# Hybrid decoder layer on eight cores: the five engine queues laid out by a list scheduler instead of in recorded order

### What is the reference?

```python
x = x + 0.5 * swiglu(rms_norm(x, ffn1_norm), w_gate1, w_up1, w_down1)   # (silu(h@g) * (h@u)) @ d
h = rms_norm(x, mix_norm)
q, k, v, u, gate_b, gate_c = split(h @ w_in)
attn = sliding_window_sink_attention(q, k, v, sinks, rel_bias_table)    # window 128, T5 bias, sinks
conv = gate_b * causal_short_conv(gate_c * u, conv_w)                   # depthwise, width 3
x = x + concat(rms_norm(attn), rms_norm(conv)) @ w_out
x = x + 0.5 * swiglu(rms_norm(x, ffn2_norm), w_gate2, w_up2, w_down2)
out = rms_norm(x, final_norm)
```

### What does the change do?

Operations are recorded as before, with the same instructions, tiles and banks, and each keeps a list of the operations that must precede it (on PSUM banks, readers on different engines now also keep their recorded order). Recording runs each operation's function against a Gauge, which gives it an assumed duration. Then `arrange` plays the five queues: a queue that comes free takes, among operations whose predecessors will be done within 150 ns, the one of lowest rank. The rank is the recorded number in the first of 12 passes and the latest allowed start, from the pass before, in the others; an operation that needs another ScalarE table is ranked 3000 later. The pass with the shortest assumed span is kept, and `emit` writes each queue in that order, with its waits. Semaphore counts follow the new order. The program order of the operations that share a buffer is kept.

```diff
-class Res:
-    __slots__ = ("w", "r")
+class Gauge:
...
+    def put(self, step, tail):
+        self.busy += step
+        self.tail = tail
+        self.n += 1
+        return self
+
+    def matmul(self, out, lhsT=None, rhs=None, start=None, stop=None, skip_group_check=None):
+        cols = 1
+        for s in rhs.shape[1:]:
+            cols *= s
+        step = max(cols / 2.4 + 2.5, 40.0 if cols > 8 else 30.0)
+        if lhsT.shape[0] == 64:
+            step *= 0.52
+        return self.put(step, 195.0)
+
+    def activation(self, out=None, in_=None, func=None, scale=None, bias=None, accum_out=None):
+        cols = 1
+        for s in in_.shape[1:]:
+            cols *= s
+        took = (170.0 if in_.space == self.psum else 200.0) + cols / 1.2
+        took += 93.0 if bias is not None else 0.0
+        took += 200.0 if accum_out is not None else 0.0
+        if func == AF.Silu:
+            self.table = "s"
+        elif func in (AF.Ln, AF.Exp):
+            self.table = "e"
+        return self.put(took - 50.0, 150.0)
+
+    def dve(self, out, ins, scalar):
+        cols = 1
+        for s in out.shape[1:]:
+            cols *= s
+        fast = out.dtype == BF16 and all(i.dtype == BF16 and i.space != self.psum for i in ins)
+        took = 150.0 + cols / (1.92 if fast else 0.96) + (60.0 if scalar else 0.0)
+        return self.put(took - 60.0, 160.0)
+
...
+class Op:
+    __slots__ = ("n", "eng", "fn", "pre", "dma", "busy", "tail", "table", "succ", "late", "at", "left", "ready", "mark", "count", "tagline", "rk", "wk")


 class Sched:
     ENG = ("pe", "act", "dve", "pool", "sp")
+    ISSUE = {"pool": 550.0, "sp": 60.0, "act": 60.0}

     def __init__(self, nc, es):
         self.nc = nc
         self.es = es
-        self.engs = {}
-        for name in self.ENG:
-            sem = es.enter_context(nc.semaphore("s_" + name))
-            self.engs[name] = dict(sem=sem, count=0, ops=[], waited={})
-        self.res = {}
+        self.ops = []
+        self.w, self.r = {}, {}
+        self.sems = {name: es.enter_context(nc.semaphore("s_" + name)) for name in self.ENG}
+        self.mark = 0

     def dma_sem(self, name):
-        return dict(sem=self.es.enter_context(self.nc.semaphore(name)), count=0)
-
-    def R(self, key):
-        r = self.res.get(key)
-        if r is None:
-            r = self.res[key] = Res()
-        return r
+        return dict(sem=self.es.enter_context(self.nc.semaphore(name)), prev=None)
+
+    def last(self, eng):
+        for o in reversed(self.ops):
+            if o.eng == eng and o.dma is None:
+                return o

     def op(self, eng, fn, reads=(), writes=(), dma=None, extra=()):
-        E = self.engs[eng]
+        o = Op()
+        o.n, o.eng, o.fn, o.dma = len(self.ops), eng, fn, dma
         rk, wk = set(), set()
         for v in reads:
             rk.update(v)
         for v in writes:
             wk.update(v)
-        need = list(extra)
+        pre = set(extra)
         for k in rk | wk:
-            r = self.R(k)
-            if r.w is not None:
-                need.append(r.w)
+            if k in self.w:
+                pre.add(self.w[k])
         for k in wk:
-            need.extend(self.R(k).r.values())
+            pre.update(self.r.get(k, ()))
+        for k in rk:
+            if k[0] == "ps" if isinstance(k, tuple) else False:
+                pre.update(q for q in self.r.get(k, ()) if q.eng != eng)
+        if dma is not None and dma["prev"] is not None:
+            pre.add(dma["prev"])
+        pre.discard(None)
+        o.pre = sorted(pre, key=lambda q: q.n)
+        g = Gauge()
+        g.psum = self.psum
+        fn(g)
+        o.busy, o.tail, o.table = g.busy, g.tail, g.table
         if dma is not None:
-            dma["count"] += 16
-            tok = (dma["sem"], dma["count"], None)
-        else:
-            E["count"] += 1
-            tok = (E["sem"], E["count"], eng)
-        mx = {}
-        for (sem, val, src) in need:
-            if src == "pe" and eng == "pe" and dma is None:
-                continue
-            k = id(sem)
-            if k not in mx or mx[k][1] < val:
-                mx[k] = (sem, val)
-        waits = []
-        for k, (sem, val) in mx.items():
-            if E["waited"].get(k, 0) >= val:
-                continue
-            E["waited"][k] = val
-            waits.append((sem, val))
-        E["ops"].append((waits, fn, tok))
-        sid = id(tok[0])
+            dma["prev"] = o
+            o.busy = self.ISSUE[eng]
+            o.tail = 2600.0
+            o.mark = g.bytes
         for k in rk:
-            self.R(k).r[sid] = tok
+            self.r.setdefault(k, set()).add(o)
         for k in wk:
-            r = self.R(k)
-            r.w = tok
-            r.r = {}
-        return tok
-
-    def emit(self, block, final_waits=()):
+            self.w[k] = o
+            self.r[k] = set()
+        self.ops.append(o)
+        return o
+
+    WINDOW = 150.0
+    SWITCH = 1283.0
+    RATE = 240.0
+
+    def reach(self, a, b):
+        if a.dma is None and a.eng == "pe" and b.eng == "pe" and b.dma is None:
+            return 0.0
+        return a.tail
+
+    def run(self, rank, fixed=None):
+        ops = self.ops
+        free = {e: 0.0 for e in self.ENG}
+        seq = {e: [] for e in self.ENG}
+        ready = [0.0] * len(ops)
+        left = [len(o.pre) for o in ops]
+        open_ = {e: [] for e in self.ENG}
+        fifo = {e: 0 for e in self.ENG}
+        table, wire = None, 0.0
+        begin = [0.0] * len(ops)
+        done = [0.0] * len(ops)
+        for o in ops:
+            if not o.pre:
+                open_[o.eng].append(o)
+        todo = len(ops)
+        while todo:
+            best = None
+            for e in self.ENG:
+                cand = open_[e]
+                if not cand:
+                    continue
+                if fixed is not None:
+                    nxt = fixed[e][fifo[e]]
+                    if left[nxt.n]:
+                        continue
+                    cand = [nxt]
+                t = max(free[e], min(ready[o.n] for o in cand))
+                if best is None or t < best[0]:
+                    best = (t, e, cand)
+            t, e, cand = best
+            lim = t + self.WINDOW
+            pick, key = None, None
+            for o in cand:
+                if ready[o.n] <= lim:
+                    k = rank[o.n]
+                    if o.table is not None and o.table != table and e == "act":
+                        k += 3000.0
+                    if key is None or k < key:
+                        pick, key = o, k
+            o = pick
+            open_[e].remove(o)
+            fifo[e] += 1
+            t = max(free[e], ready[o.n])
+            if o.table is not None and o.table != table:
+                t += self.SWITCH
+                table = o.table
+            begin[o.n] = t
+            end = t + o.busy
+            free[e] = end
+            if o.dma is not None:
+                wire = max(wire, end) + o.mark / self.RATE
+                done[o.n] = end = wire
+            else:
+                done[o.n] = end
+            seq[e].append(o)
+            todo -= 1
+            for s in o.succ:
+                r = end + self.reach(o, s)
+                if r > ready[s.n]:
+                    ready[s.n] = r
+                left[s.n] -= 1
+                if left[s.n] == 0:
+                    open_[s.eng].append(s)
+        return max(done), seq, begin, done
+
+    def slack(self, span, seq, begin, done):
+        ops = self.ops
+        late = [span] * len(ops)
+        follow = {}
+        for e in self.ENG:
+            for a, b in zip(seq[e], seq[e][1:]):
+                follow[a.n] = b
+        for o in sorted(ops, key=lambda q: -begin[q.n]):
+            t = span - (done[o.n] - begin[o.n])
+            for s in o.succ:
+                t = min(t, late[s.n] - self.reach(o, s) - (done[o.n] - begin[o.n]))
+            if o.n in follow:
+                t = min(t, late[follow[o.n].n] - o.busy)
+            late[o.n] = t
+        return late
+
+    def arrange(self, passes=12):
+        for o in self.ops:
+            o.succ = []
+        for o in self.ops:
+            for q in o.pre:
+                q.succ.append(o)
+        rank = [float(o.n) for o in self.ops]
+        best = None
+        for i in range(passes):
+            span, seq, begin, done = self.run(rank)
+            if best is None or span < best[0]:
+                best = (span, seq, begin, done)
+            rank = self.slack(span, seq, begin, done)
+        self.best = best
+
+    def emit(self, block, final=()):
+        seq = self.best[1]
+        counts = {}
+        for e in self.ENG:
+            n = 0
+            for o in seq[e]:
+                if o.dma is None:
+                    n += 1
+                    o.count = n
+                else:
+                    k = id(o.dma)
+                    counts[k] = counts.get(k, 0) + 16
```

(69 more changed lines are left out.)

### What does the profiler show before the change?

One profiled execution on the slowest core, in us unless ns is written; L12 is line 12 of the kernel. 1 busy time (PEld: TensorE's weight loads), 2 busy tenths in 40 slices (PEclk: granted clock), 3 DMA queues, 4 the chain that ended last, 5 costly groups with the idle time before them and its releaser, 6 DMA issues.

```text
span 1264.2 us, 18047 instructions; the slowest of 8 cores (1254.6 to 1264.2 us)
## 1 busy us (share of the span) xinstructions
PE 1127.0 (89%) x5773; PEld 522.9 (41%) x5884; DVE 763.3 (60%) x1385; ACT 483.8 (38%) x827; POOL 98.6 (8%) x182
## 2 busy tenths in 40 slices
PE   4899999998568889999998999999956898999995
PEld 1445555544224334444443444444423343444442
DVE  3466658454434677767574787754544558666844
ACT  4244441223334354553415455212333444554212
POOL 1010000110000001101010010102000000101010
PEclk9999999999779999999999999999988899999998
DMA  8544336457102129546254555746811023445453
GB/s 183 112 71 93 72 63 142 80 91 137 19 1 34 34 51 216 97 88 104 47 95 86 116 118 133 146 107 109 152 18 17 17 51 63 80 92 93 79 92 133
DMA packets 36859, 111.63 MB, mean 88 GB/s; under 512 B 3616, under 2 KB 13984, under 8 KB 36000
## 3 DMA queue, kind: packets, MB, share of 16 engines
q0 software_dynamic: 31584, 88.62, 40.8%
q1 hardware_dynamic: 4752, 20.78, 4.7%
q10 hardware_dynamic: 432, 1.07, 0.3%
HBM read 190.67 MB, written 8.39 MB: 157 GB/s over the span
## 4 chain that ended last, share of the span: by engine, by line
PE 75%; DVE 9%; issue 6%; DMA 4%; ACT 4%; DVEq 0%; ACTq 0%; SPq 0%; POOL 0%; POOLq 0%
PE psall L583 36%; PE psall L850 14%; PE psall L983 9%; PE psall L1251 4%; PE psall L813 3%; PE psall L595 2%; DMA w_sb<-wf 2%; PE psall L548 2%; PE psall L706 2%; DMA w_sb<-wm 1%; DVE psall L1137 1%; DVE w_sb L379 1%; DMA x_sb<-xs 1%; ACT pT_sb L1140 1%; PE psall L1083 1%
## 5 line engine op out<-in xcount | busy, mean ns | idle before, releaser
L583 PE MATMUL psall<-hq_sb,w_sb 128*128 128x512 bf16 x1319 | 306.6, 380 | 10.8 <-DVE x_sb L717 2.1
L583 PE MATMUL psall<-ht_sb,w_sb 128*128 128x512 bf16 x983 | 229.8, 379 | 14.6 <-DVE w_sb L379 6.5
L583 PEld LDWEIGHTS psall<-hq_sb,w_sb 128*128 128x128 bf16 x1344 | 129.9, 98 | 174.2 <-issue 24.6
L379 DVE TENSOR_TENSOR w_sb<-w_sb 128x512 bf16<-128x512 bf16 (+1 forms) x480 | 185.4, 414 | 22.0 <-DMA w_sb<-wf 1.2
L514 DVE TENSOR_TENSOR u_sb<-psall,u_sb 128x512 f32<-128x512 f32 x168 | 115.7, 690 | 122.5 <-ACT u_sb L511 96.8
L362 POOL DMA_DIRECT2D w_sb<-wf x148 | 82.8, 560 | 1017.6 <-DVE a_sb L525 311.6
L983 PE MATMUL psall<-hq_sb,w_sb 128*128 128x512 bf16 x527 | 139.7, 421 | 23.1 <-ACT pT_sb L1140 16.9
L583 PEld LDWEIGHTS psall<-ht_sb,w_sb 128*128 128x128 bf16 x1008 | 95.9, 98 | 135.7 <-issue 26.6
L511 ACT ACTIVATE u_sb<-psall 128x512 f32<-128x512 f32 x168 | 100.3, 597 | 133.1 <-PE psall L583 125.0
L541 ACT ACTIVATE sq_sb<-x_sb 128x512 bf16<-128x512 f32 x112 | 68.0, 627 | 193.7 <-DVE x_sb L717 141.7
L850 PE MATMUL psall<-a_sb,w_sb 128*128 128x512 bf16 x514 | 120.4, 379 | 2.4 <-DVE x_sb L717 1.7
(11 more groups left out here) (94 smaller groups left out, 858.6 us busy)
## 6 DMA issues: line engine op xcount, KB each, us to landing
w_sb<-wf POOLq DMA_DIRECT2D x128, 512.0 KB, 6.6
w_sb<-wm POOLq DMA_DIRECT2D x16, 768.0 KB, 15.0
outT<-x_sb SPq DMA_DIRECT2D x16, 512.0 KB, 3.5
w_sb<-wf POOLq DMA_DIRECT2D x20, 384.0 KB, 7.8
x_sb<-xs SPq DMA_DIRECT2D x2, 2048.0 KB, 20.6
x_sb<-xs SPq DMA_DIRECT2D x6, 512.0 KB, 14.5
eb_sb<-biasT SPq DMA_DIRECT2D x2, 1024.0 KB, 7.8
mk_sb<-maskT SPq DMA_DIRECT2D x2, 1024.0 KB, 12.4
```

The lines of the kernel that those rows point to most:

```text
L379: S.op("dve", lambda e: e.tensor_tensor(out=w[:, o, 0:c], in0=w[:, i0, 0:c], in1=w[:, i1, 0:c], op=op), reads=[w.k(i0, slice(0, c)), w.k(i ...
L583: inst = e.matmul(ps[b], lhsT=w[:, wi, c * 128:(c + 1) * 128], rhs=h_op(which, c)[0], start=(start and c == 0), stop=(c == 3), skip_group_ ...
```

### What were the times without the change?

| | before |
|---|---|
| time, median of 3 runs (range) | 1267.45 us (1267.04 to 1268.57) |
| span of the profiled execution, slowest core | 1264.2 us |
| spans of all eight cores | 1254.6 to 1264.2 us |
| TensorE (PE) busy | 1127.0 us, 89% |
| VectorE (DVE) busy | 763.3 us, 60% |
| ScalarE (ACT) busy | 483.8 us, 38% |
| PE's share of the chain that ended last | 75% |
| mean granted TensorE clock, slowest core | 0.966 |
| HBM traffic | 157 GB/s over the span |

### What did the forecast say?

TensorE was taken to set the time, busy 1127.0 of 1264.2 us, so its idle time and clock could be won: 1267 - 32 - 12 - 4 = 1219 us; forecast 1220 us, range 1196 to 1257.

### Faster or slower?

Run time went down by 5.6%.

With all queues laid out by the scheduler the kernel takes 1196.7 us (median), against 1268.0 us before. That is 71 us less: ratio 0.9439, 95% interval 0.9423 to 0.9454. Each median is of four executions, and the ratio leaves out one of each four, in which the cores of one die were granted a lower clock (it took 1301.9 us after, the other three 1194.9 to 1197.8 us). The profiled execution took 1195.6 us, beside a span of 1194.1 us.

What follows compares the result with a forecast made beforehand.

Steps and rivals of the forecast that it cites:

- The loop named: Mixers: next block's scores wait for bias add, queued on VectorE behind anb, which waits for ScalarE's square, logarithm and exponential.
- The two terms of the mixers: Attention and convolution stretches in both mixers: 32 us less idle time and 12 us less busy time from the clock.
- 32 us of idle time: Four mixer stretches, 150 us together: perhaps 32 of 50 us idle go, with PSUM banks still in recorded order.
- 12 us for the clock: Same four mixer stretches: 99.7 busy us, at a clock of about 0.82 on average, should lose some 12 us.
- The feed-forward parts were called full: Feed-forward parts: already full, 4 us to win from fewer waits on the weight sums.
- Nothing at the start, where the loads rule: Start of the kernel: no gain taken, since the loads set the time there.
- The danger named: Feed-forward parts: too-short assumed weight transfers stop TensorE 1.3 us at each of 44 pairs, 57 us, giving 1280; slower 0.12.

### Why was the prediction right, and where its sizes were off?

The kernel took 1196.7 us, where 1220 was forecast in a range of 1196 to 1257. By stage the measured 71 us are 78 us won in the two mixers and 18 in the later feed-forward stages, less 26 lost up to the first mixer.

The main cause is that in the two mixers the queues of VectorE, ScalarE and TensorE each stood at an operation that wasn't ready while a later one was, and that taking the ready one first removes this. With only the mixers laid out anew, and the feed-forward parts in the old order, the kernel took 1182.2 us, 85 us less than the 1267.5 us of the kernel before on the same chip; TensorE's idle time in the mixers fell from 70.6 to 8.8 us, and its busy time from 252.2 to 230.5 us as its granted clock rose from 0.88 and 0.91 to 1.00.

- That the gain lies in the mixers, and that the queues' order and nothing in the data causes the waits, was right. The profile before gave it away: TensorE busy for two thirds of the time in four stretches of the mixers, waits of 53.3 us for the exponentials, and a chain that goes from the norm of one block to the bias add of the next, which needs nothing from it.
- The loop named exists: in VectorE's queue the bias adds of the next block stand behind the product that applies this block's norm (anb). With that product alone moved behind the adds the kernel took 1231.8 us, 36 us less. It was told as the loop, and it is one of three places. In ScalarE's queue the exponential stands behind the square of the block before; TensorE's own queue stands at a matmul whose bank isn't free. With TensorE's queue alone laid out anew in the mixers the kernel took 1236.8 us (31 less), with VectorE's alone 1257.8 us (10 less), with VectorE's and ScalarE's 1222.7 us (45 less), with all 1182.2 us (85 less, more than the 76 of the two together).
- The two terms of the mixers were too small. 32 us of idle time were forecast; it was 60 (70.6 to 10.7). Four stretches with 50 us of idle time were taken for the whole, which was 70.6, and only two thirds of them were given, because banks keep their recorded order; that order cost hardly anything, since with the mixers alone laid out anew 8.8 us of idle time were left. 12 us for the clock were 18.5, since the clock was low beyond these stretches too.
- The feed-forward parts were called full, with 4 us to win. FFN 2 with the second FFN 1 became 10.2 us shorter, the last FFN 2 7.8 us: 18 us, and all of it was idle time.
- "Nothing at the start, where the loads rule" was the step that failed outright. The first stage took 26 us more. The loads rule there, and the change altered them: it let five weight loads of 512 KB leave at 1.6 us instead of 18.4, beside those of x, whose loads then took 20.0 instead of 14.5 us. The load of the identity matrix took 33.1 instead of 13.4 us, and VectorE, whose new queue has it early, stood for it. With all six weight loads waiting for x again, in an otherwise unchanged new kernel, it took 1175.0 us, 22 us less, and the first stage 283.0 us, against 301.8 with the change and 275.6 before.
- So a forecast of 1220 us stands beside 1196.7 because the gains were sized too small, 44 us for 78 in the mixers and 4 us for 18 in the feed-forward parts, and a loss of 26 us wasn't seen. The errors partly cancel, and that is luck: the measured time lies 0.7 us inside the range's lower end of 1196, and the same kernel without the loss from the early weight loads, 1175.0 us, lies below it.
- The danger named was that a weight transfer takes longer than the program assumed, so that TensorE's tightly laid queue stops at its head in the feed-forward parts, for 57 us in all. It came, but small, and through VectorE's queue. In the first FFN 1 VectorE stood 7.6 us at the sums of a weight that took 15.0 us to land (some 5 us had been assumed), and TensorE 5.5 us for the additions behind them. This is most of what the first stage still lost with the early loads put right; no run isolates it. A stop of 8.3 us at 43 us followed from the late loads and went with them. From 427 to 852 us TensorE's waits are 3.2 us at most for any one cause.

The Trainium skill's page "Perfetto Trace Analysis", section "Tensor Engine Instruction (MATMUL, LD_WEIGHTS)", says that the execution queues of VectorE, ScalarE and GpSimd are strictly first in, first out. For ScalarE the trace with VectorE's queue alone laid out anew agrees: an exponential whose adds had ended by 341.5 us started at 343.57 us, behind the square that stands ahead of it.

The Trainium skill's page "DMA: Bandwidth & Descriptors", section "Issuing engines are not separate DMA queues", says that transfers started by ScalarE, SyncE or GpSimd run on the same 16 DMA engines and interleave. The start agrees: loads issued by GpSimd lengthened those of SyncE from 14.5 to 20.0 us.

### What carries over to other kernels?

In a kernel whose queues are written by hand, look in the chain for a step that goes from one block's work to the next block's with no data between them; it is a place in a queue, and it can be moved. Queues that feed each other have to be moved together: VectorE's alone gave 10 us of 85, VectorE's and ScalarE's 45, all of them 85.

Before an order is made free, list what the old order guaranteed without saying so. A load that was late only because it stood behind another one becomes early, and needs a dependence of its own; five such loads here cost 22 us. And where a layout is frozen, look for the operations that wait for a transfer: here two of them stood at the head of VectorE's queue for 7.7 and 7.6 us, with work behind them that TensorE needed.

Forecasts of idle time should be taken over the whole stage, with the clock that comes back, and not over its worst stretches.

### What did the runs show of the hardware that was not expected?

The granted clock came back whole once the gaps were filled: in the mixers before, with single waits of up to 5.9 us, it was 0.88 and 0.91 on average, and 0.74 in the worst stretch; with TensorE busy for 96% of the time there (the mixers alone laid out anew, 1182.2 us) it was 1.00. The same matmuls then took 21.6 us less of busy time, a quarter of the mixers' gain of 83.5. Some 2% of TensorE's matmul records are missing in the trace before (5773 of 5884), so its busy time, and this share, are slightly under-read. Only slightly: in the feed-forward stages, where both kernels have the same order, 82 records fewer go with 1.5 us less of busy time.
